# The first halves of the six fine decay levels move from GpSimd to VectorE in the readout of a gated linear recurrence

**Profiler page.** One profiled execution on the slowest core, in us unless ns is written; L12 is line 12 of the kernel. 1 busy time (PEld: TensorE's weight loads), 2 busy tenths in 40 slices (PEclk: granted clock), 3 DMA queues, 4 the chain that ended last, 5 costly groups with the idle time before them and its releaser, 6 DMA issues. The chain is left out here.

```text
span 3785.5 us, 45714 instructions
## 1 busy us (share of the span) xinstructions
PE 3409.6 (90%) x18969; PEld 1682.2 (44%) x18969; DVE 1982.5 (52%) x2923; ACT 1211.7 (32%) x1786; POOL 636.5 (17%) x372
## 2 busy tenths in 40 slices
PE   4999568999899999999997898677999899999997
PEld 2655432222246555555553554522322464444444
DVE  5682978466535333333337682976565363333334
ACT  3222643344444211111114222642344342221112
POOL 0000310678700000000000000301789100000000
PEclk8999888899999999999998999887999999999999
DMA  5210034100130111111101210051000301111111
GB/s 209 68 37 2 4 142 159 42 1 11 28 112 1 51 43 41 40 40 40 45 23 56 68 35 4 4 211 36 1 9 12 117 18 51 50 51 56 51 45 45
DMA packets 216735, 194.71 MB, mean 51 GB/s; under 512 B 10647, under 2 KB 180818, under 8 KB 216530
## 3 DMA queue, kind: packets, MB, share of 16 engines
q1 hardware_dynamic: 216530, 191.81, 16.1%
HBM read 168.00 MB, written 14.68 MB: 48 GB/s over the span
## 5 line engine op out<-in xcount | busy, mean ns | idle before, releaser
L705 PE MATMUL feed_acc<-feed_aa,feed_w 128*128 128x512 f16 (+1 forms) x3936 | 763.5, 355 | 0.0
L705 PE MATMUL feed_acc<-hh,feed_w 128*128 128x512 f16 (+1 forms) x3936 | 753.6, 354 | 5.2 <-DVE feed_w L987 5.2
L705 PEld LDWEIGHTS feed_acc<-feed_aa,feed_w 128*128 128x128 f16 x3936 | 388.7, 99 | 377.5 <-issue 15.3
L705 PEld LDWEIGHTS feed_acc<-hh,feed_w 128*128 128x128 f16 x3936 | 386.0, 98 | 369.9 <-DVE feed_w L987 5.8
L341 PE MATMUL in_acc<-hh,in_w 128*128 128x512 f16 (+1 forms) x2088 | 399.2, 354 | 75.3 <-DVE in_w L331 62.9
L1910 POOL TENSOR_TENSOR at_accp<-at_accp,at_p 128x1024 f32<-128x1024 f32 x192 | 451.4, 2351 | 90.2 <-ACT at_p L1943 82.3
L1964 DVE TENSOR_REDUCE at_mx<-at_small 128x1 f32<-128x512 f32 (+1 forms) x492 | 316.9, 686 | 251.4 <-PE at_small L2020 248.9
L1943 ACT ACTIVATE at_p<-at_sT 128x1024 f32<-128x1024 f32 x246 | 251.9, 1024 | 355.3 <-PE at_sT L2050 355.3
L341 PEld LDWEIGHTS in_acc<-hh,in_w 128*128 128x128 f16 (+1 forms) x2088 | 207.9, 100 | 264.4 <-DVE in_w L331 63.4
L1046 DVE SCALAR_TENSOR_TENSOR y<-feed_acc,y 128x1280 f32<-128x1280 f32 (+1 forms) x96 | 130.3, 1357 | 331.5 <-PE feed_acc L705 331.5
L1033 DVE TENSOR_TENSOR feed_r<-feed_r 128x1280 f32<-128x1280 f32 (+1 forms) x56 | 76.1, 1359 | 418.7 <-ACT feed_r L840 418.7
(11 more groups left out here) (295 smaller groups left out, 3944.2 us busy)
## 6 DMA issues: line engine op xcount, KB each, us to landing
pre<-in_w_ff SPq DMA_DIRECT2D x84, 512.0 KB, 4.0
pre_wada<-in_w_ada SPq DMA_DIRECT2D x20, 2048.0 KB, 7.9
feed_stage<-in_w_ff SPq DMA_DIRECT2D x44, 512.0 KB, 3.7
in_stage<-in_w_in SPq DMA_DIRECT2D x36, 512.0 KB, 4.2
set_wada<-in_w_ada SPq DMA_DIRECT2D x4, 2048.0 KB, 15.8
pre<-in_w_out SPq DMA_DIRECT2D x12, 512.0 KB, 4.9
x<-x_scratch SPq DMA_DIRECT2D x3, 2048.0 KB, 9.9
xin<-in_x SPq DMA_DIRECT2D x8, 512.0 KB, 7.1
```

The costliest lines, as they stand in the source:

```text
L705: last = nc.tensor.matmul(out[:, b:b + cn], w[:, wh, k, m0:m0 + P], src[:, sh, k, a + b:a + b + cn], start=(k == 0 and wh == 0 and sh == 0 ...
```

**Old kernel.**

| | value |
|---|---|
| time, median of 3 | 3789.37 us |
| profiled execution: time, span | 3787.26 us, 3785.5 us |
| busy in the span: TensorE, VectorE, ScalarE, GpSimd | 90%, 52%, 32%, 17% |
| first halves on GpSimd, line 2243 | 108 of 128x256, medians 697 and 726 ns |
| second halves on VectorE, line 2356 | 216 of 128x128, medians 282 to 284 ns |
| multiply of 128x256 on VectorE, line 2368 | 36, median 414 ns |
| masked copies on VectorE, line 2380 | 108, median 733 ns |
| granted TensorE clock of the span | 0.951 |

**Task.**

```python
b = jnp.cumsum(g_, axis=-2)
diff = b[..., :, None, :] - b[..., None, :, :]
decay = jnp.where(lower_tri, jnp.exp(jnp.where(lower_tri, diff, 0.0)), 0.0)
scores = jnp.einsum('bhtd,bhsd,bhtsd->bhts', q_, k_, decay)
o = jnp.einsum('bhts,bhsv->bhtv', scores, v_) + jnp.einsum('bhtd,bhdv->bhtv', q_ * jnp.exp(b), state)
```

**Change tried.** GpSimd's loop over the blocks goes, and with it the semaphore `s_a1`. VectorE makes the first half of each fine level itself, in one instruction of 128x256, ahead of the two instructions that make the second half.

```diff
             @block.gpsimd
             def _(pool):
                 nc.gpsimd.memset(tiny[:, :], Z_TINY).then_inc(s_tiny, 1)
-                for b in range(nb):
-                    pool.wait_ge(s_val, b + 1)
-                    if b >= 2:
-                        pool.wait_ge(s_x, b)
-                    if b >= 3:
-                        pool.wait_ge(s_sc, 4 * (b - 2))
-                    for i, h in fine:
-                        last = nc.gpsimd.tensor_tensor(half(X[b % 3][:, :, i, :], h, 0), mid(b, h),
-                                                       half(val[:, b % 2, :, :], h, 0), ALU.subtract)
-                    last.then_inc(s_a1, 1)
...
                     if b >= 2:
-                        act.wait_ge(s_a1, b - 1)
                         act.wait_ge(s_a2, b - 1)
...
-                    act.wait_ge(s_a1, b + 1)
                     act.wait_ge(s_a2, b + 1)
...
                 def values(b):
-                    if b >= 2:
-                        dve.wait_ge(s_a1, b - 1)
                     if b >= 3:
                         dve.wait_ge(s_sc, 4 * (b - 2))
...
                     for i, h in fine:
+                        nc.vector.tensor_tensor(half(X[b % 3][:, :, i, :], h, 0), mid(b, h), half(val[:, b % 2, :, :], h, 0),
+                                                ALU.subtract)
                         for d in range(2):
...
                 dve.wait_ge(s_r, 2)
-                dve.wait_ge(s_a1, nb)
                 newton(nc, dve, Chain(s_n), mean[0:RR, :], root[0:RR, :], tmp[0:RR, :])
```

More of the change, by code:

```diff
@@ L2202, in outputs @@
         po, S = [x[:, 0, :, :] for x in bank], [x[:, 1, :, :] for x in bank]
-        s_val, s_a1, s_a2, s_e, s_x, s_sc, s_cp, s_A, s_o, s_ov, s_minus = (sem(nm + x) for x in (
-            "val", "first_halves", "second_halves", "exp", "x", "scores", "level_copied", "scores_merged", "o", "o_out",
+        s_val, s_a2, s_e, s_x, s_sc, s_cp, s_A, s_o, s_ov, s_minus = (sem(nm + x) for x in (
+            "val", "halves", "exp", "x", "scores", "level_copied", "scores_merged", "o", "o_out",
             "middles_negated"))
```

**Predicted.** VectorE, without a gap, was taken to set the pace in the readout. The terms 28.2 - 4.6 - 4.7 gave +18.9 us, so 3808.3 us, with 3803 to 3812.5 to hold 8 times in 10.

**After the run.** Slower: a run takes 0.52% more time than it did.

The changed kernel takes 3808.25 us, the median of four runs (3807.53 to 3808.57), against 3788.82 us before, measured beside it. The ratio is 1.0052 with a 95% interval of 1.004 to 1.0064: slower by 0.5%.

The account below looks back on a forecast made before the run.

Parts of the forecast that it names:

- the moved work is added there in full: Middle of the readout, third to last blocks: six VectorE operations make 2.0 us a block, 28.2 us added over 14.
- ScalarE's wait for GpSimd: Middle of the readout loop: this 2.41 us wait costs nothing, as VectorE reaches the `decay` it feeds later anyway.
- The first two blocks win 1.15 us each: First two blocks of both layers: second halves no longer slowed beside GpSimd, 5.6 us becomes 4.4; 4.6 us won in all.
- The strongest way to the other side: Steady blocks: GpSimd slows VectorE's masked copies too; 39 us back over 14 blocks, kernel near 3769 us; no separate chance given.
- with GpSimd gone ScalarE is ahead, and this wait should vanish: Each layer's end: VectorE's wait for the last block's exponential goes, 4.7 us won in both layers.
- what the stages lost reached the end: Readout stage in the whole kernel: it stands alone between its neighbours, so all of +18.9 us reaches the end.

**Why the prediction was right, and where one of its terms was not.**

The change moved six subtractions of each 128-token block from GpSimd to VectorE. The time went from 3788.82 to 3808.25 us (ratio 1.0052, interval 1.004 to 1.0064); the forecast was 3808.3 us.

**The main cause: VectorE has no gap in the middle of the readout, and six instructions were put into it.** The prediction said that the moved work is added there in full, at the distance of starts. In the trace a middle block of the readout grew from 10.98 to 12.93 us. (A stage below is the readout of one layer, up to the first instruction of VectorE behind it.) With three of the six instructions moved it took 11.99 us, and the kernel 3796.85 us (ratio 1.0026): the growth goes with the count. TensorE's granted clock is 0.76 with six and 0.78 with three, and one block of the kernel before took 10.99 us at a clock of 0.73, so the clock does not explain it. Over the 14 blocks from the third on, eight in layer 0 and six in layer 1, this is 27.4 us, for which the prediction had 28.2 (it wrote 14 x 2.0, which is 28.0; 28.2 comes out with the unrounded price of about 0.336 us). The small difference is in the masked copies: six of them went from about 4.58 to about 4.51 us with GpSimd away, and 14 times 0.07 us is 1 us. The new instructions start 0.33 to 0.34 us ahead of the next one, as forecast.

**ScalarE's wait for GpSimd was worth nothing in the middle.** The prediction said so, since VectorE comes later to what ScalarE makes. It held: the wait of 2.41 us for GpSimd is gone, ScalarE now waits 1.2 us for VectorE's subtractions at the same place, and no block got shorter.

**The first two blocks win 1.15 us each.** The prediction took this from VectorE's subtractions for the second halves, which last up to 0.92 us beside GpSimd and 0.28 us alone. The stage's start got shorter by 2.33 and 2.32 us in the two layers, 4.65 against the forecast 4.6. With the first halves of only these blocks moved, the two stages were 4.6 us shorter in the trace; the kernel took 3785.71 us beside 3788.06 (ratio 0.9993, interval 0.9983 to 1.0002), so its time does not show the gain. With GpSimd's wait for VectorE's multiply by the queries (`decay`) taken away, so that it runs beside the second halves in every block, a block took 14.11 us and the kernel 3826.70 us (ratio 1.0104), which shows the cause. The Trainium skill, page SBUF — State Buffer, section Who interferes with whom, says that a VectorE instruction with two inputs in SBUF contends with a GpSimd instruction that reads SBUF, and that one with at most one such input, outside certain modes, does not. The traces agree on both sides: the subtractions, with two inputs in SBUF, go from 0.28 to 0.92 us, and the masked copies, whose data come from PSUM and only whose mask lies in SBUF, take 733 ns beside GpSimd and 727 ns without it.

**The strongest way to the other side did not happen.** It was that GpSimd slows the masked copies too, and that taking it away gives back up to 39 us. They gave back about 0.07 us a block, 1 us in all.

**The failed step: "with GpSimd gone ScalarE is ahead, and this wait should vanish", counted as 4.7 us in full.** This is VectorE's wait for ScalarE's last exponential, before it multiplies the last block by the queries (the last `decay`). It did vanish, 2.34 and 2.35 us, but the stretch behind it, to the end of the stage, grew by 1.53 us in layer 0 and 0.97 us in layer 1. The net term is 2.2 us and not 4.7. In that stretch VectorE now waits for TensorE's scores and ScalarE's copies of them, 2.16 us in layer 0 where it was 0.68. TensorE enters it with a granted clock of 0.57 and 0.70 of full over 5 us, where it had 1.00 in both layers before: in layer 0 sixteen small matmuls took 2.02 us that took 1.14 us. Over eight such stretches of four kernels the growth up to VectorE's last multiply by the gate, behind the last block, falls from 1.53 to 0.01 us as the clock there rises from 0.57 to 1.00, with one stretch out of order. With three of the six instructions moved, the wait was down to 0.53 and 0.52 us in the two layers; the growth was 0.01 us at a clock of 1.00 and 0.72 us at 0.69. So the loss of the wait does not cost this by itself. The clock is the likely cause; it was not changed by itself, so this is not shown.

**Why the sum still came out.** By the trace the two stages grew by 12.5 and 8.1 us, 20.6 in all, against a forecast of 18.9: the end of the stage was forecast 2.5 us too good and the middle 0.8 us too dear. The span of the profiled execution grew by 20.8 us, so what the stages lost reached the end, as the prediction said. The median of the runs moved by 19.4 us. That the forecast was met to the tenth is luck: it added 18.9 us to 3789.37, and the kernel before measured beside the change was 3788.82; in a later set of runs it was 3788.06. The mechanism and the main term were right, and one of the terms was half as large as said.

**What to carry to other kernels.**

Work that moved to the engine that sets the pace was paid here by the distance of its starts (0.34 us), though the same instruction took 0.7 us on the engine it came from; find the engine without a gap in the stage and count starts there. Look at what a helper engine runs beside: here it costs under 0.1 us a block beside the masked copies and 3.1 us beside the subtractions, so the wait that kept it from the subtractions was worth 39 us. When a wait at the end of a stage is counted as gained, ask what else caught up during it, and at what clock the next engine will enter.

**What the runs showed of the hardware that was not expected.**

TensorE's granted clock in the readout was lower where the blocks were longer, though the matmuls are the same. In five middle blocks of the kernel before, 10.98 to 11.02 us long, it is 0.98, 1.00, 1.00, 0.73 and 0.96. With three of the six instructions moved, and blocks of 12.0 us, it is 0.78 or 0.79; with all six, and 12.93 us, 0.76; with GpSimd beside the subtractions, and 14.11 us, 0.74 to 0.83. In the changed kernel TensorE waits 3.0 and 3.3 us for VectorE in two such blocks, and soon after runs 32 matmuls in 3.78 and 3.79 us in place of 2.06. The Trainium skill, page TensorE: Matmul & The Clock Gate, section Part 1: The HAM clock gate, says that the gate follows how busy the engine was and moves between two levels; the bursts at 3.79 and 2.06 us agree with two levels. In the middle of the stage this cost nothing that shows, because TensorE is not what the block waits for. At its end VectorE does wait for TensorE, and there the stage lost 1.0 to 1.5 us a layer, probably by the clock.
